# A hybrid decoder layer on eight cores: launch loads, recurrence order, phase split and output order changed together

### Which function is being tuned?

```python
h = rmsnorm(x, g_pre)
proj = h @ w_in                      # 2048 -> 15360 columns, fed to three branches
u = c_val * sigmoid(c_glu)           # A: linear unit, then causal conv of width 31
pA = (silu(layernorm(conv(u))) * silu(c_silu)) @ w_conv_out
f = lb + (1 - lb) * sigmoid(hf)      # B: gated recurrence, 8 heads, 128x128 state
o, S_new = hgrn2_scan(q, f, v, S0)   # chunks of tokens: A = q k^T masked, o = A v + q S
pB = (rmsnorm(o) * silu(hog)) @ w_hgrn_out
pC = (softmax(aq mk^T) mv * silu(a_silu)) @ w_attn_out    # C: 256 memory tokens
merged = sum(sigmoid(gate_i) * p_i)
y = rmsnorm(x + merged @ w_out, g_final)
```

### Which lines change?

Five parts, in one edit:

1. **Launch.** SP issues x0, the identity alone, `cols`, x1; then waits for the first two weight loads before x2; the rest of `consts` goes between x5 and x6. POOL waits for x2 after its fourth load and for `consts` before its steps. DVE makes the identity last of a shorter beginning; the other small constants become a step `I` behind V 4. Three buffers `xn`; the order is NA 0 to 2, then NT j+1, NA j+3, V j; later NT j+10, NA j+12.
2. **Recurrence.** O of chunk n-1 takes the place of R of n-1 behind s0+2+2n, and R of n-1 stands behind s0+3+2n.
3. **Linear unit.** L1305 is turned: it writes each phase in one run and reads both sources with a step of four elements.
4. **Output order and loads.** Tiles 0 to 3 block by block, then tiles 4 to 8 one by one with their four blocks. Two more weight buffers (22 to 26 and 185 to 189 KiB), 16 in all; the eight over `hT` are filled one behind each of the first eight Y steps. SP issues x2, x3 at YT, `gfin` after eight Y steps, x4 to x8 at the steps of block 3. PE waits only for the third of `merged` it reads.
5. **Output norm.** ACT squares each block of 512 behind its Y step; at YN DVE adds the four sums, ACT does Ln and Exp, DVE multiplies; the last tile in four pieces, each stored on its own.

```diff
-    wunit = [Region(u, u + 4).at("wu%d" % i, (P, 2048), BF16) for i, u in enumerate([26 + 4 * i for i in range(6)] + [58 + 4 * i for i in range(8)])]
+    wunit = [Region(u, u + 4).at("wu%d" % i, (P, 2048), BF16) for i, u in enumerate([26 + 4 * i for i in range(6)] + [58 + 4 * i for i in range(8)] + [22, 185])]
...
-    put("NA", 0)
-    put("NA", 1)
+    for i in range(3):
+        put("NA", i)
     put("NT", 0)
     for j in range(9):
-        put("NA", j + 2)
         put("NT", j + 1)
+        put("NA", j + 3)
         put("V", 0, j)
+        if j == 4:
+            put("I")
     for j in range(6):
-        put("NA", j + 11)
         put("NT", j + 10)
+        if j < 5:
+            put("NA", j + 12)
...
         for n in range(8):
             after(s0 + 2 + 2 * n, "A", hb, n)
             if n > 0:
-                after(s0 + 2 + 2 * n, "R", hb, n - 1)
+                after(s0 + 2 + 2 * n, "O", hb, n - 1)
             after(s0 + 2 + 2 * n, "U", hb, n)
-            after(s0 + 3 + 2 * n, "O", hb, n)
-        after(s0 + 18, "R", hb, 7)
+            if n > 0:
+                after(s0 + 3 + 2 * n, "R", hb, n - 1)
+        after(s0 + 18, "O", hb, 7)
         after(s0 + 18, "Z", hb)
+        after(s0 + 19, "R", hb, 7)
...
-    for cb in range(4):
-        for tl in range(9):
-            put("Y", cb, tl)
-            if cb == 3:
-                after(len(dense), "YN", tl)
+    y_order = [(cb, tl) for cb in range(4) for tl in range(4)] + [(cb, tl) for tl in range(4, 9) for cb in range(4)]
+    for cb, tl in y_order:
+        put("Y", cb, tl)
+        if cb == 3:
+            after(len(dense) + (0 if tl < 8 else -1), "YN", tl)
...
-    f_last = [-1] * 6 + [max(i for i, s in enumerate(dense) if s[0] == "MG")] * 8
+    y_units = [max(i for i, s in enumerate(dense) if s[0] == "MO" and s[1] == 12)] * 2
+    first_load = [-1] * 6 + [y0 + i for i in range(8)] + y_units
+    f_last = list(first_load)
...
-    xn = [Region(181 + 4 * i, 185 + 4 * i).at("xs%d" % i, (P, D), BF16) for i in range(2)]
+    xn = [Region(lo, lo + 4).at("xs%d" % i, (P, D), BF16) for i, lo in enumerate((181, 185, 202.5))]
...
             elif kind == "Y":
-                e.wait_ge(mm_dve, MM[144])
+                e.wait_ge(mm_dve, MM[142 + tl // 3])
...
-        await_all(e, END_INIT)
+        e.wait_ge(i_dve, 6)
...
-                if i >= 2:
-                    e.wait_ge(nt_pe, i - 1)
+                if i >= 3:
+                    e.wait_ge(nt_pe, i - 2)
...
+            elif kind == "Y":
+                e.wait_ge(y_dve, y_no[cb, tl] + 1)
...
+                e.activation(out=junk2[:, n % 4 * 512:n % 4 * 512 + 512], in_=xr[tl][:, cb * 512:(cb + 1) * 512], func=AF.Square, accum_out=gstat[:, at:at + 1]).then_inc(ysq_act, 1)
             elif kind == "YN":
-                e.activation(out=junk2, in_=xr[tl], func=AF.Square, accum_out=g3[:, 0:1]).then_inc(yn_act, 1)
...
-                e.tensor_tensor(out=row[:, :, m0:m0 + nm].rearrange("p s m -> p m s"), in0=ps[:, 0:4 * nm].rearrange("p (m s) -> p m s", s=PH), in1=sg[:, 0:4 * nm].rearrange("p (m s) -> p m s", s=PH), op=ALU.mult).then_inc(gu_dve, 1)
+                e.tensor_tensor(out=row[:, :, m0:m0 + nm], in0=ps[:, 0:4 * nm].rearrange("p (m s) -> p s m", s=PH), in1=sg[:, 0:4 * nm].rearrange("p (m s) -> p s m", s=PH), op=ALU.mult).then_inc(gu_dve, 1)
...
+                e.tensor_reduce(out=gstat[:, 3 * tl:3 * tl + 1], in_=gstat[:, 60 + 4 * tl:64 + 4 * tl], axis=mybir.AxisListType.X, op=ALU.add).then_inc(ys_dve, 1)
...
+                n = D if tl < 8 else 512
+                for c0 in range(0, D, n):
+                    o = xr[tl][:, c0:c0 + n]
+                    e.scalar_tensor_tensor(out=o, in0=o, scalar=gstat[:, 3 * tl + 2:3 * tl + 3], in1=gfin[:, c0:c0 + n], op0=ALU.mult, op1=ALU.mult).then_inc(yn_dve, 1)
...
         for n, i in enumerate(load_behind[-1]):
+            if n == 4:
+                e.wait_ge(x_in[2], 16)
             load(i)
+        e.wait_ge(c_in, 16)
...
             if i == 1:
-                e.dma_start(out=cols, in_=cols_d[:, :]).then_inc(c_full, 16)
-                e.dma_start(out=consts, in_=consts_d[:, :]).then_inc(c_full, 16)
+                e.dma_start(out=ident_f, in_=consts_d[:, K_IDENT:K_IDENT + P]).then_inc(ident_in, 16)
+                e.dma_start(out=cols, in_=cols_d[:, :]).then_inc(cols_in, 16)
+            if i == 6:
+                e.dma_start(out=consts[:, P:NCONST], in_=consts_d[:, P:NCONST]).then_inc(c_in, 16)
+            if i == 2:
+                for u in range(2):
+                    e.wait_ge(w_sem[u], 16)
...
-                for tl in range(2, 9):
+                for tl in range(2, 4):
                     e.dma_start(out=xr[tl], in_=x_d[tl * P:(tl + 1) * P, :]).then_inc(xr_in[tl], 16)
+            elif s[0] == "Y" and s[1] == 2 and s[2] == 0:
+                e.wait_ge(y_dve, 8)
                 e.dma_start(out=gfin, in_=gfin_d[:, :]).then_inc(gfin_in, 16)
+            elif s[0] == "Y" and s[1] == 3 and 1 <= s[2] < 6:
+                tl = s[2] + 3
+                e.wait_ge(y_dve, y_no[3, s[2]] - 2)
+                e.dma_start(out=xr[tl], in_=x_d[tl * P:(tl + 1) * P, :]).then_inc(xr_in[tl], 16)
```

More of the change, by code:

```diff
@@ L319, in build_program @@
     put("YT")
-    for cb in range(4):
-        for tl in range(9):
-            put("Y", cb, tl)
-            if cb == 3:
-                after(len(dense), "YN", tl)
+    y_order = [(cb, tl) for cb in range(4) for tl in range(4)] + [(cb, tl) for tl in range(4, 9) for cb in range(4)]
+    y_no = {o: i for i, o in enumerate(y_order)}
+    y0 = len(dense)
+    for cb, tl in y_order:
+        put("Y", cb, tl)
+        if cb == 3:
+            after(len(dense) + (0 if tl < 8 else -1), "YN", tl)
     for n in sorted(behind):
@@ L477, in build_program @@
     xr = [Region(lo, lo + 8).at("xr%d" % i, (P, D), F32) for i, lo in enumerate(xr_at)]
-    gfin = Region(183, 191).at("gfin_sb", (P, D), F32)
+    gfin = Region(196.5, 204.5).at("gfin_sb", (P, D), F32)
     junk2 = Region(191, 195).at("junk2", (P, D), BF16)
@@ L644, in front @@
                 for k in range(KC):
-                    ins = e.transpose(out=tp[i % 2][:, k, :], in_=xn[i % 2][:, k * P:(k + 1) * P], identity=ident_bf)
+                    ins = e.transpose(out=tp[i % 2][:, k, :], in_=xn[i % 3][:, k * P:(k + 1) * P], identity=ident_bf)
                 ins.then_inc(nt_pe, 1)
@@ L916, in front @@
                 e.activation(out=g3[:, 2:3], in_=g3[:, 1:2], func=AF.Exp, scale=-0.5).then_inc(n_act, 1)
+            elif kind == "I":
+                e.wait_ge(i_dve, 7)
+                e.activation(out=lbc[:, 8:16], in_=lbc[:, 0:8], func=AF.Exp).then_inc(i_act, 1)
+                e.wait_ge(i_act, 1)
+                e.activation(out=lbc[:, 8:16], in_=lbc[:, 8:16], func=AF.Ln, bias=1.0).then_inc(i_act, 1)
+                e.wait_ge(i_act, 2)
+                e.activation(out=lbc[:, 8:16], in_=lbc[:, 8:16], func=AF.Exp, scale=-1.0).then_inc(i_act, 1)
+                e.wait_ge(i_dve, 9)
             elif kind == "V":
@@ L1153, in act_program @@
         nc.scalar.preload_act_table_set("natural_log_exp_and_others")
[L1154 to L1160, removed]
         for s in steps:
@@ L1169, in front @@
                 e.wait_ge(n_act, 3 * i + 3)
-                e.tensor_scalar(out=xn[i % 2], in0=xt[i % 3], scalar1=gstat[:, 3 * i + 2:3 * i + 3], scalar2=None, op0=ALU.mult).then_inc(nx_dve, 1)
+                e.tensor_scalar(out=xn[i % 3], in0=xt[i % 3], scalar1=gstat[:, 3 * i + 2:3 * i + 3], scalar2=None, op0=ALU.mult).then_inc(nx_dve, 1)
+            elif kind == "I":
+                e.tensor_tensor(out=lbc[:, 0:8], in0=cols[:, C_LB0:C_LB0 + 8], in1=cols[:, C_LB1:C_LB1 + 8], op=ALU.subtract).then_inc(i_dve, 1)
+                bg = cols[:, C_BGATE:C_BGATE + 48]
+                e.tensor_scalar(out=bg, in0=bg, scalar1=0.5, scalar2=None, op0=ALU.mult).then_inc(i_dve, 1)
+                e.wait_ge(i_act, 3)
+                e.tensor_scalar(out=lbc[:, 16:24], in0=lbc[:, 8:16], scalar1=-1.0, scalar2=None, op0=ALU.mult).then_inc(i_dve, 1)
+                e.wait_ge(c_in, 16)
+                e.wait_ge(i_pool, 2)
             elif kind == "NT":
@@ L1484, in dve_program @@
         e.memset(ap=zero_bf, constant=0.0).then_inc(i_dve, 1)
[L1486 to L1490 removed]
+        e.wait_ge(ident_in, 16)
+        e.tensor_copy(out=ident_bf, in_=ident_f).then_inc(i_dve, 1)
         for s in steps:
@@ L1500, in load @@
             view, src, sem, value, units = w_loads[i]
-            for old in sorted({holds[u] for u in units if u in holds}):
-                e.wait_ge(*w_done[old])
+            for u in units:
+                if u in holds:
+                    e.wait_ge(*w_done[holds[u]])
+                elif u >= 6:
+                    e.wait_ge(d_pe, first_load[u] + 1)
             e.dma_start(out=view, in_=src).then_inc(sem, 16)
@@ L1508, in pool_program @@
         e.memset(ap=AT[1], constant=0.0).then_inc(i_pool, 1)
-        for i in load_behind[-1]:
```

(4 more changed lines are left out.)

40 lines of the change are left out of this document (20 added, 20 removed).

### What does the profiler show before the change?

How to read it: one execution, slowest core, us unless ns; L and a number is a source line. 1 busy time by engine, 2 the same in 40 slices (tenths; PEclk the granted TensorE clock), 3 DMA queues, 4 the chain that set the end, 5 groups by cost and what they waited for, 6 DMA issues and landing times.

```text
span 1697.1 us, 29583 instructions; the slowest of 8 cores (1682.0 to 1697.1 us)
## 1 busy us (share of the span) xinstructions
PE 1567.6 (92%) x10436; PEld 916.8 (54%) x10436; DVE 655.7 (39%) x1108; ACT 530.7 (31%) x1061; POOL 221.0 (13%) x315
## 2 busy tenths in 40 slices
PE   2879899988988879999999999999999999999797
PEld 1444454545655546765555566666666666665343
DVE  2673443366563346545523342222222222222116
ACT  2553644364452235554323331111111111111005
POOL 1000000235344101111111000000000000001000
PEclk9999999999999999999999999999999999999999
DMA  9533232364967756888996344454454444547905
GB/s 237 185 109 57 44 50 38 67 124 110 171 130 160 158 128 123 156 147 139 175 166 113 65 87 84 64 75 63 68 74 60 73 68 64 75 64 153 236 1 223
DMA packets 93435, 186.08 MB, mean 110 GB/s; under 512 B 12240, under 2 KB 56400, under 8 KB 88400
## 3 DMA queue, kind: packets, MB, share of 16 engines
q0 software_dynamic: 39248, 116.41, 43.6%
q1 hardware_dynamic: 54048, 67.79, 12.7%
HBM read 274.67 MB, written 22.54 MB: 175 GB/s over the span
## 4 chain that ended last, share of the span: by engine, by line
PE 76%; DMA 8%; ACT 6%; DVE 5%; issue 4%; SPq 1%; POOL 0%; ACTq 0%; DVEq 0%; POOLq 0%
PE dps L617 72%; DMA wu<-wt 3%; DMA xr<-x 2%; DMA S0f<-shgrn 1%; DMA hgrn_s<-S0f 1%; ACT xs L912 1%; ACT Sb L1130 1%; DVE uph L1305 1%; DVE hT L1176 1%; DVE fb L1196 0%; PE aav L617 0%; ACT rr L1143 0%; PE asc L617 0%; DMA conv_p<-ufp_t 0%; ACT fs L929 0%
## 5 line engine op out<-in xcount | busy, mean ns | idle before, releaser
L617 PE MATMUL dps<-hT,wu 128*128 128x384 bf16 (+2 forms) x5376 | 934.3, 329 | 11.2 <-DVE qT L1222 5.0
L617 PEld LDWEIGHTS dps<-hT,wu 128*128 128x128 bf16 x5376 | 518.2, 99 | 366.8 <-issue 29.7
L1095 ACT ACTIVATE gt<-dps,cols 128x384 f32<-128x384 f32 x144 | 83.6, 580 | 464.5 <-PE dps L617 464.5
L1503 POOL DMA_DIRECT2D wu<-wt x132 | 71.5, 544 | 939.5 <-PE dps L617 890.3
L1433 DVE SCALAR_TENSOR_TENSOR tt<-gt,dps 128x384 f32<-128x384 f32 x96 | 53.3, 555 | 262.2 <-PE dps L617 262.2
L617 PE MATMUL dps<-wu,merged 128*128 128x512 bf16 x576 | 127.0, 382 | 11.7 <-DVE xr L1442 10.1
L617 PEld LDWEIGHTS dps<-wu,merged 128*128 128x128 bf16 x576 | 56.4, 98 | 82.2 <-issue 16.6
L1431 DVE SCALAR_TENSOR_TENSOR acc<-gt,dps 128x384 f32<-128x384 f32 x48 | 26.6, 555 | 145.7 <-PE dps L617 145.7
L617 PE MATMUL dps<-wu,hT 128*128 128x512 bf16 x288 | 67.7, 390 | 13.5 <-DMA wu<-wt 8.9
L617 PE MATMUL dps<-ob,wu 128*128 128x384 bf16 x384 | 70.3, 326 | 0.0
L617 PE MATMUL dps<-aconv,wu 128*128 128x384 bf16 x384 | 70.3, 326 | 0.0
(11 more groups left out here) (196 smaller groups left out, 1572.5 us busy)
## 6 DMA issues: line engine op xcount, KB each, us to landing
wu<-wt POOLq DMA_DIRECT2D x132, 512.0 KB, 7.0
wu<-w_proj POOLq DMA_DIRECT2D x48, 256.0 KB, 6.8
xt<-x SPq DMA_DIRECT2D x9, 1024.0 KB, 13.0
xr<-x SPq DMA_DIRECT2D x9, 1024.0 KB, 23.5
y<-xr SPq DMA_DIRECT2D x9, 1024.0 KB, 3.9
xt<-xprev SPq DMA_DIRECT2D x8, 1024.0 KB, 6.1
S0f<-shgrn SPq DMA_DIRECT2D x32, 256.0 KB, 3.3
hgrn_s<-S0f SPq DMA_DIRECT2D x32, 256.0 KB, 3.8
```

The lines of the kernel that those rows point to most:

```text
L617: ins = e.matmul(out=out, lhsT=l, rhs=r, start=(i == 0), stop=(i == n - 1))
L1095: e.activation(out=gt[n % 2], in_=dps[bank_of[d_no[s]]][:, 0:384], func=AF.Tanh, scale=0.5, bias=cols[:, C_BGATE + i * 16 + f:C_BGATE + i ...
L1503: e.dma_start(out=view, in_=src).then_inc(sem, 16)
```

### What were the times without the change?

| what | us |
|---|---|
| median of 3 runs (lowest, highest) | 1702.64 (1701.16, 1707.96) |
| the profiled execution | 1698.64 |
| its slowest core's span (first to last instruction) | 1697.1 |
| spans of the eight cores | 1682.0 to 1697.1 |
| mean granted TensorE clock, by core | 0.985 to 0.990 of full |
| busy: PE, weight load, DVE, ACT, POOL | 1567.6, 916.8, 655.7, 530.7, 221.0 |

### What was predicted before the run?

PE, busy 92% of the span, was taken as the bound. Gains of 11.4 + 8 + 3 + 4.5 + 12.6 + 1.0 = 40.5 us took 1698.6 to 1658.1; the median's 4.0 offset gave 1662, range 1650 to 1676.

### Did it help?

Faster: a run takes 2.3% less time than it did.

| | before | after |
|---|---|---|
| median of the runs (lowest, highest), us | 1701.9 (1700.94, 1707.96), 4 runs | 1663.05 (1659.92, 1666.43), 4 runs |
| ratio, 95% interval | | 0.9768 (0.9752 to 0.9783) |
| the profiled execution, us | 1698.64 | 1666.43 |
| its slowest core's span | 1697.1 (core 0) | 1664.7 (core 6) |
| median span of the eight cores | 1691.5 | 1657.0 |

In some executions the cores of one die run at a lower granted clock, and the time is up to 15% longer; every time and ratio here is from the others.

The account below looks back on a forecast made before the run.

Parts of the forecast that it names:

- behind SP's new wait stand x2 and all later tiles, and on them norm 2; PE needs that only after V 0: Launch: delaying x2, later tiles and norm 2 behind SP's wait would not hold up the first V; no cost charged.
- The term: Launch: the first V, released by the fourth weight load, would start at 32 instead of 35.36, 3.3 us earlier.
- V 0 still at 35: Launch: a named sign of a wrong forecast, the first V not starting earlier; near 32 was expected.
- The V steps: Launch: with three buffers PE sets the rate, 0.5 us off each of eight steps, 4.1 us.
- The F and Q steps: Launch, from V 8's end to the first PV: DVE's stretch, 35.8 us becoming 31.8, 4 us less.
- First recurrence: First run of the recurrence: `Sb` leaves the path, `ob` is late next with 2.4 us left; 8 us gained.
- Second recurrence and linear unit: Second run: 3.0 us from fewer `Sb` waits, plus 4.5 us from the cheaper L1305 and a wait on `uph`.
- the first rival: X steps: the state path takes over and the 11 us of both recurrences come back there; 1673 us, chance 0.13.
- The price of L1305: Linear unit: 0.79 us for 384 elements and 0.63 for 288, priced at L1475's 1.66 ns per element.
- the slower rival: Linear unit: both strided reads cost more than the scattered writes; at 10 ns per element 1719 us, chance 0.02.
- Output: Y stretch: 14.1 us of waits and slow steps less 1.5 us of new wait for weights, 12.6 us gained.
- the term for the store: Kernel's end: the smaller last store saves 0.4 us, within an end term of 1.0 us.

Follow-up runs that it names:

- the second: The changed kernel run again with no edit, compared with the kernel before: 1664.76 us, ratio 0.9768.

### Why was the prediction right, and where it was not?

**What bounds.** PE's waits pointed to the right places: each part of the change, alone, took time off, 16.5, 8.9, 4.4 and 15.0 us by the four ratios. What the waits did not tell is what would be waited for next.

**Launch, 11.4 forecast, 12.7 measured.** The step "behind SP's new wait stand x2 and all later tiles, and on them norm 2; PE needs that only after V 0" failed. PE does not need norm 2, but DVE has it ahead of the scaling that PE needs. The term was 3.3 and 0.3 came of it; "V 0 still at 35" had been named as a sign of being wrong, and it came. The run with norm 2 moved starts V 0 when its weights land. The transfers were judged too slow besides: the fourth weight landed at 26.4 and not at 32. But an early V 0 is not kept whole, since 7 us at V 0 became 1.1 to 1.8 at the first PV: that x tile 5 would be late next was not said. The V steps gave 7.7 instead of 4.1, because two of them lie 8.7 us apart where I had 9.5 (and the parts named there add up to 9.6): the transposes start 3.46 us after a V step of 3.62 and the next V 0.9 after them, so their times overlap. The F and Q steps gave about 5.4 instead of 4 in the slowest cores. Two terms that were too small covered the one that was not there.

**First recurrence, 8 forecast, 7.6 measured** (6.8 alone). `Sb` is off the path and `ob` is next, as said. Its size was low: 5.8 us over both runs, where 2.4 were charged in the first and 2 to 4 were named as what would show.

**Second recurrence and linear unit, 7.5 forecast, 1.3 measured in the first execution and 5.9 in the second.** In cores at clock 1.00 the order of O and R gave 1.6 where 3 was forecast, and the rest of the change 4.6 to 4.9 where 4.5 was forecast. So the two terms were near, 6.2 to 6.5 in all. In the cores that wait for the states, the states' path and the lower clock behind its waits took this back. It was the first rival, with the wrong reach: I had it take the gain of both runs, and it took most of the second's and 1 to 3 us of the first's (117.8 without the stores).

**The price of L1305**, 0.79 and 0.63 forecast, is 0.84 and 0.67. The nearest row was the right guide. DVE's saving over all of it is 22.9 us; the forecast's own prices give 24, where its text has 26. The read from SBUF with a step of 16 bytes costs 0.75 ns per element ((840 - 554) / 384) and the one from PSUM nothing. The Trainium skill's note on cachelines (SBUF — State Buffer, Door 1: The DMA port swizzle) is borne out by the first. What the Trainium skill says there of PSUM, it says of matmuls, and no such cost showed on VectorE; the measurement decides. The price is far from the 4.45 ns of the scattered write, and from the 8.5 at which the slower rival would have begun.

**Output, 12.6 forecast, 13.2 measured.** The weight loads were as tight as reckoned: 2.2 us of waits in three pieces for 1.5. (24.33 / 7 is 3.48 and not 3.46; by that the waits and slow steps before were 12.0 and not 12.6.) The end gave 2.3 for 1.0: the term for the store was mis-sized. A last store of 256 KB to landing took 2.4 us, where I took 3.8 from stores that share the queues. The Trainium skill's fit (DMA: Bandwidth & Descriptors, Anatomy of one DMA) gave an estimate of 2.4 for the term, and the 2.3 by the cores' medians agrees with it.

**The whole.** 40.5 forecast, 38.9 by the medians of the runs, 34.5 by the median spans of the two profiled executions. In those, a miss of 6 us in the second run and 3 at V 0 was met by 3.6 more from the V steps, 1.4 from F and Q and 1.3 at the end. That the total was within about 1 us of the forecast is luck to that extent; the range was not.

**Still open.** Why single state transfers take so long in some cores and not in others was not settled. Over both executions the longest one of the stretch took 10.9 to 17.9 us in each of the nine cores that waited, and 9.0 to 10.6 in the seven that did not. Beside the one shown, POOL issued three weight loads and SP four `U` transfers, but the program has every core issue the same.

### What carries over to other kernels?

When an edit makes a transfer later on purpose, follow what waits for it on every engine in that engine's own order, and not only what the bounding engine needs: an in-order engine hands the delay to whatever stands behind it. When a wait is taken off a stretch that also runs a ring of buffers through memory, compare the ring's time per round with the new length of the stretch; here the round had 23 us, and two slow transfers (10.98 and 12.60) filled it. Look at all cores and at more than one execution: the same stage of the same kernel was 161 us in some cores and 173 in others, and its median 170.7 in one execution and 166.1 in the next. And compare it at equal granted clock (1.00 against 0.96 here), or the slow steps behind a wait are taken for something else.

### What was not expected of the hardware?

- VectorE read float32 from PSUM with a step of 16 bytes at the plain price (554 ns for 384 elements); the same step in SBUF cost 0.75 ns per element more, and a bf16 write scattered over four phases 4.45 ns per element in all.
- ScalarE's float32 write scattered in the same way cost 0.91 ns per element more (873 against 523 ns).
- Stores of 256 KB landed in 2.4 us (the median of four) at the end of the kernel, and one took 10.98 in the middle.
- In the stretch from the first to the last GG, a core with 4.5 us of waits for the states lost another 5.5 us to steps at the lower clock (0.96 in place of 1.00).
